# Norms applied at the eviction, a regrouped scan, and matmuls ordered by kind in a two-block model kernel

**Profile.** How to read it: one execution, slowest core, us unless ns; L and a number is a source line. 1 busy time by engine, 2 the same in 40 slices (tenths; PEclk the granted TensorE clock), 3 DMA queues, 4 the chain that set the end, 5 groups by cost and what they waited for, 6 DMA issues and landing times.

```text
span 3150.1 us, 59658 instructions
## 1 busy us (share of the span) xinstructions
PE 2956.9 (94%) x24352; PEld 2878.0 (91%) x24352; DVE 981.2 (31%) x1520; ACT 1307.0 (41%) x1472; POOL 2287.0 (73%) x925
## 2 busy tenths in 40 slices
PE   6889998988999998899899988999999999999998
PEld 6889997687999997799899888999999999999998
DVE  1202446212000002320269899230402204042421
ACT  4355361144444333334444455334343433434333
POOL 5567740064888883388778844889898998999995
PEclk9999998588999999799999999999999999999999
DMA  6345430043555552155444454546455565656653
GB/s 231 121 145 170 155 106 14 1 136 105 188 185 190 193 190 94 54 174 198 158 162 176 177 195 187 201 173 227 174 210 205 191 225 182 227 180 220 226 192 115
DMA packets 85671, 523.87 MB, mean 166 GB/s; under 512 B 8657, under 2 KB 23121, under 8 KB 24402
## 3 DMA queue, kind: packets, MB, share of 16 engines
q1 hardware_dynamic: 68258, 489.12, 44.2%
q10 hardware_dynamic: 17328, 33.56, 2.9%
HBM read 503.77 MB, written 18.87 MB: 166 GB/s over the span
## 4 chain that ended last, share of the span: by engine, by line
POOL 46%; issue 39%; PE 13%; POOLq 1%; DVE 1%; ACT 0%; DVEq 0%; ACTq 0%
POOL wlo L364 46%; PE banks L1142 13%; POOLq L363 0%; POOLq L358 0%; DVE T L695 0%; DVE dec L843 0%; DVE at__83 L851 0%; DVE qkv L809 0%; ACT expr L540 0%; DVE ycv L799 0%; ACT L441 0%; ACT whi L387 0%; ACT T L432 0%; DVE ycv L797 0%; ACT rstd L440 0%
## 5 line engine op out<-in xcount | busy, mean ns | idle before, releaser
L364 POOL TENSOR_TENSOR wlo<-raw,whi 128x1024 fp32r<-128x1024 f32 x920 | 2282.4, 2498 | 808.1 <-ACT whi L387 806.1
L1142 PE MATMUL banks<-xhi,whi 128*128 128x256 f32 x5568 | 1562.8, 281 | 86.9 <-issue 43.9
L1142 PE MATMUL banks<-xlo,whi 128*128 128x256 f32 x5568 | 1553.4, 279 | 0.0
L1142 PE MATMUL banks<-xhi,wlo 128*128 128x256 f32 x5568 | 1552.7, 279 | 0.0
L387 ACT ACTIVATE whi<-raw 128x1024 fp32r<-128x1024 f32 x920 | 953.7, 1059 | 884.2 <-PE banks L1142 869.8
L1142 PEld LDWEIGHTS banks<-xhi,whi 128*128 128x128 f32 x5568 | 1057.7, 190 | 98.5 <-issue 52.0
L1142 PEld LDWEIGHTS banks<-xlo,whi 128*128 128x128 f32 x5568 | 1058.4, 190 | 0.2
L1142 PEld LDWEIGHTS banks<-xhi,wlo 128*128 128x128 f32 x5568 | 1056.2, 190 | 0.0
L1142 PE MATMUL banks<-hid_lower,whi 128*128 128x256 f32 x2048 | 568.5, 278 | 0.0
L1142 PE MATMUL banks<-hid_upper,whi 128*128 128x256 f32 x1536 | 426.9, 278 | 5.7 <-DVE hid_lower L1121 5.3
L1142 PE MATMUL banks<-hid_upper,wlo 128*128 128x256 f32 x1536 | 426.7, 278 | 0.0
(11 more groups left out here) (292 smaller groups left out, 1709.0 us busy)
## 6 DMA issues: line engine op xcount, KB each, us to landing
raw<-in_w_exp SPq DMA_DIRECT2D x256, 1024.0 KB, 4.8
raw<-in_w_in SPq DMA_DIRECT2D x132, 1024.0 KB, 4.9
raw<-in_w_out SPq DMA_DIRECT2D x32, 1024.0 KB, 4.9
raw<-in_w_br SPq DMA_DIRECT2D x16, 1024.0 KB, 4.8
raw<-in_w_q SPq DMA_DIRECT2D x16, 1024.0 KB, 4.9
gates<-gst ACTq DMA_DIRECT2D x16, 1024.0 KB, 4.2
gch<-gates ACTq DMA_DIRECT2D x7, 2048.0 KB, 12.7
raw<-in_w_kv SPq DMA_DIRECT2D x8, 1024.0 KB, 8.7
```

What stands on the lines that cost most here:

```text
L364: pool.tensor_tensor(wlo[:, s, :, :], raw[:, j, h * HALF:(h + 1) * HALF, :], whi[:, s, :, :].bitcast(F32), ALU.subtract).then_inc(lo_ready, 1)
L1142: return nc.tensor.matmul(o, lhsT, rhs, start=start, stop=stop, **k)
```

**Timings so far.**

| | before |
|---|---|
| median time | 3158.0 us |
| profiled execution: its own time, its span | 3151.86 us, 3150.1 us |
| TensorE busy | 2956.9 us (94%) |
| GpSimd busy | 2287.0 us (73%) |
| ScalarE busy | 1307.0 us (41%) |
| VectorE busy | 981.2 us (31%) |
| mean granted TensorE clock | 0.957 |

**Task.**

```python
def rmsnorm(x, g):
    y = xf * lax.rsqrt(jnp.mean(xf * xf, axis=-1, keepdims=True) + EPS)
    return y * g
# first block
h = rmsnorm(x, ln_g);  proj = h @ w_in                # gMLP, delta rule, cross attention
m = rmsnorm(mem, mem_norm_g);  mk, mv = jnp.split(m @ w_mem_kv, 2, axis=-1)
def step(state, inp):                                 # 4 chunks of 64 tokens, 8 heads
    v_new = val_c - jnp.einsum('bhid,bhde->bhie', kcd_c, state)
    o_c = jnp.einsum('bhid,bhde->bhie', qg_c, state) + jnp.einsum('bhij,bhje->bhie', ai_c, v_new)
    state = state * jnp.exp(gl_c)[..., None, None] + jnp.einsum('bhid,bhie->bhde', kd_c, v_new)
x = rmsnorm(x + mixed @ w_out, final_g)
# second block
h = rms_norm(x, norm_mix_gain);  x = x + hybrid_mixer(h, w_in_2, ...)   # ends in merged @ w_out_2
h = rms_norm(x, norm_ffn_gain);  x = x + peer_ffn(h, w_query, sub_keys, expert_u, expert_v)
return rms_norm(x, norm_final_gain)
```

**Modification.** The projections read values times the norm's weights, without 1/rms; VectorE multiplies by 1/rms when it evicts a unit (`normed_unit`). The sums of squares run between units of the following segment. Behind the two output projections each residual tile is split into `bhi` and `blo` as soon as its unit is evicted, and the next segment starts from these; from the second segment on (or the experts) the kernel uses a normalised copy that is made beside the units. Behind the first block two norms follow each other: their roots come from two sums, `T16` (squares) and `sq2` (squares weighted by the gain). The order of the second input projection's units changes so that the first 16 are evicted by VectorE. The first `residual_tiles` below is ScalarE's, the second VectorE's.

```diff
+            def residual_tiles(u0, gain, second=None):
+                for u in range(OUT_UNITS):
+                    conv_unit(0, u0, u + 1)
+                    act.wait_ge(evac[u % 2], (u0 + u) // 2 + 1)
+                    act.activation(bhi[:, u, :], X[:, u, :], ACT.Copy, scale=gain(u)).then_inc(sg("res_hi"), 1)
+                    if second is not None:
+                        act.activation(sq2[:, u, :], X[:, u, :], ACT.Square, scale=second(u))
+                    act.activation(T16[:, u, :], X[:, u, :], ACT.Square).then_inc(sg("res_sq"), 1)
...
+            def residual_tiles(n, u0, gain):
+                for u in range(OUT_UNITS):
+                    dve.wait_ge(pe_half, 2 * (u0 + u) + 2)
+                    dve.tensor_tensor(X[:, u, :], unit_ps[:, u % 2, 0:S], X[:, u, :], ALU.add).then_inc(evac[u % 2], 1)
+                    dve.wait_ge(sg("res_hi"), KT * n + u + 1)
+                    dve.scalar_tensor_tensor(blo[:, u, :], X[:, u, :], gain(u), bhi[:, u, :].bitcast(F32), ALU.mult, ALU.subtract
+                                             ).then_inc(sg("res_lo"), 1)
+            def normed_unit(u0, u, dst, by, scale=None):
+                dve.wait_ge(pe_half, 2 * (u0 + u) + 2)
+                src = unit_ps[:, u % 2, 0:S]
+                if scale is None:
+                    ins = dve.tensor_tensor(dst, src, by[:], ALU.mult)
+                else:
+                    ins = dve.scalar_tensor_tensor(dst, src, scale, by[:], ALU.mult, ALU.mult)
+                ins.then_inc(evac[u % 2], 1)
...
-            norm(0, mem_in, G_MEM, T16, 0)
-            segment(U_KV, 4, into(mk))
-            segment(U_KV + 4, 4, into(mvf))
...
-            norm(1, X, G_LN, T16, 1)
...
+            lower(L_MEM, T16, mem_hi, mem_lo)
+            dve.wait_ge(norm_std, N_MEM + 1)
+            for u in range(KV_UNITS):
+                normed_unit(U_KV, u, (mk, mvf)[u // 4][:, u % 4, :], rstd)
...
+                if u in (4, 5):
+                    dve.wait_ge(norm_std, N_X + 1)
+                    scale_tiles(range(8 * (u - 4), 8 * (u - 3)), X, lambda k: gain_col(G_LN, k), rstd_x, T16, lin_src)
```

The matmuls of a half unit on TensorE, before and after (`fresh` marks the first two units of a segment, or the first one, whose activations are being split; they wait for them by quarters):

```diff
-                    pe.wait_ge(lo_ready, u * 2 + (2 * j + h + 1))
                     for k in range(HALF):
...
-                        mm(oo, a, hi[:, x, :], start=first, stop=False)
-                        mm(oo, a, lo[:, x, :], start=False, stop=False)
-                        z = mm(oo, b, hi[:, x, :], start=False, stop=last)
+                    pe.wait_ge(hi_ready, u * 2 + (2 * j + h + 1))
+                    for k in range(HALF):
+                        upper_x(k)
+                        mm(oo, whi[:, s0 + h, k, :], hi[:, tile(k), :], start=opens and k == 0, stop=False)
...
+                    if fresh is not None:
+                        with_lower_w(False)
+                        z = with_lower_x(closes)
+                    else:
+                        with_lower_x(False)
+                        z = with_lower_w(closes)
```

The start, with the loads in another order and the norm sums behind the first units, and the two segments behind the first block, on TensorE:

```diff
-            pe.wait_ge(cst_in, 16 * 7)
-            norm_sums(0)
-            segment(U_KV, KV_UNITS, ready=0)
+            unit(U_KV, mem_hi, mem_lo, split(L_MEM))
+            pe.wait_ge(cst_in, 16 * 6)
+            norm_sums(N_MEM, src=mem_sq)
+            for u in range(1, 4):
+                unit(U_KV + u, mem_hi, mem_lo)
+            pe.wait_ge(norm_std, N_MEM + 1)
+            norm_sums(N_X)
+            for u in range(4, KV_UNITS):
+                unit(U_KV + u, mem_hi, mem_lo)
...
-            residual_segment(2, U_OUT, ready=2)
-            norm_sums(3)
-            segment(U_IN2, 16, ready=3)
+            residual_tiles(0, U_OUT, split(L_MIXED), True)
+            segment(U_IN2, 16, False, bhi, blo, tiles(0), lambda: tile_sums(0, range(12, KT), True))
+            segment(U_IN2 + 16, 16, fresh=split(L_IN2))
...
-            residual_segment(4, U_OUT2, ready=5)
-            segment(U_Q, OUT_UNITS, ready=6)
+            residual_tiles(1, U_OUT2, split(L_MERGED))
+            segment(U_Q, OUT_UNITS, False, bhi, blo, tiles(1), lambda: tile_sums(1, range(12, KT)))
```

```diff
+            def clear(bank, rows=slice(0, P)):
+                mm(bank[rows], ones[CHUNK:CHUNK + 1, rows], vn[0][CHUNK:CHUNK + 1, 0:4, :].rearrange("p h n -> p (h n)"), True, False)
...
+            for t in range(TT):
+                for b in range(2):
+                    for rows_ in halves:
+                        clear(val[t][:, b * 512:(b + 1) * 512], rows_)
+            for t, rows_ in ((1, halves[1]), (1, halves[0]), (0, halves[1]), (0, halves[0])):
...
+                    z = mm(val[t][rows_, h * P:(h + 1) * P], qt[:, 2 * h + t, rows_], vb[:, 2 * h + t, :], False, first_chunk and last(h))
...
             for cch in range(CHUNKS):
...
-                    pe.wait_ge(sg("state"), cch)
-                for h in range(8):
-                    o = psf[pr, h * P:(h + 1) * P]
-                    z = mm(o, qt[pr, 2 * h + t, pr], vb[pr, 2 * h + t, :], True, cch == 0)
-                    if cch:
-                        z = mm(o, kcd[:, 2 * h + t, pr], st[cch % 2][:, h, :], False, True)
+                    for h in range(8):
+                        if h % 4 == 0:
+                            pe.wait_ge(sg("state"), 2 * (cch - 1) + h // 4 + 1)
+                        z = mm(val[t][pr, h * P:(h + 1) * P], kcd[:, 2 * h + t, pr], st[cch % 2][:, h, :], False, last(h))
...
+                    clear(scan_o)
+                    for h in range(8):
+                        mm(o(h), st[cch % 2][:, h, :], qkv[:, h, cch * CHUNK:(cch + 1) * CHUNK], False, False)
...
                 if cch < CHUNKS - 1:
                     for h in range(8):
-                        z = mm(psf[:, 1536 + h * P:1536 + (h + 1) * P], kd[pr, 2 * h + t, :], vn[pr, h, :])
-                    z.then_inc(sg("ds_mm"), 1)
+                        z = mm(scan_ds[:, h * P:(h + 1) * P], kd[:, 2 * h + t, :], vn[cch % 2][:, h, :])
...
                 for h in range(8):
-                    if cch:
-                        mm(o(h), st[cch % 2][:, h, :], qkv[:, h, cch * CHUNK:(cch + 1) * CHUNK], True, False)
-                    z = mm(o(h), vn[pr, h, :], ait[pr, 2 * h + t, pr], cch == 0, True)
+                    z = mm(o(h), vn[cch % 2][:, h, :], ait[:, 2 * h + t, pr], cch == 0, cch == 0 or h == 7)
```

More of the change, by code:

```diff
@@ L53 @@
 G_MEM, G_LN, G_FINAL, G_MIX, G_FFN, G_OUT = range(6)
+N_MEM, N_X, N_X1, N_X3, N_OUT = range(5)
+L_MEM, L_X, L_MIXED, L_IN2, L_ATT, L_MERGED, L_EXP = range(7)
 def shape_constants():
@@ L331, in stream @@
                         load(src, u0, i, j)
-            for i in range(KV_UNITS // RING):
+            load(ap["w_kv"], U_KV, 0, 0)
+            sp.dma_start(cst[:], ap["consts"]).then_inc(cst_in, 16)
+            load(ap["w_kv"], U_KV, 0, 1)
+            sp.dma_start(X[:], ap["x"]).then_inc(x_ld, 16)
+            sp.dma_start(cw[:], ap["conv"]).then_inc(cst_in, 16)
+            sp.dma_start(wab[:], ap["w_abf"]).then_inc(cst_in, 16)
+            sp.dma_start(small[:, 0:1], ap["dn_g"]).then_inc(cst_in, 16)
+            sp.dma_start(small[:, 1:9], ap["gmlp_ln"]).then_inc(cst_in, 16)
+            sp.dma_start(small[:, 16:48], ap["head_rows"]).then_inc(cst_in, 16)
+            load(ap["w_kv"], U_KV, 0, 2)
+            load(ap["w_kv"], U_KV, 0, 3)
+            for i in range(1, KV_UNITS // RING):
                 for j in range(RING):
@@ L575, in _ @@
[L575 to L585, removed]
@@ L586, in _ @@
-            act.activation(fl[:], fl[:], ACT.Ln, bias=1.0).then_inc(sg("f_ln"), 1)
-            segment(U_IN2 + 32, 48)
+                rsqrt_of(odn_rs[:, :, cols], scan_ss.rearrange("p (h n) -> p h n", h=8), P).then_inc(sg("odn_rs"), 1)
+            for cch in range(CHUNKS):
+                pr = slice(CHUNK * (cch % 2), CHUNK * (cch % 2) + CHUNK)
+                act.wait_ge(sg("vnew_mm"), cch + 1)
+                if cch == 0:
+                    act.wait_ge(sg("vn_zero"), 2)
+                act.activation(vn[cch % 2][pr, 4:8, :].rearrange("p h n -> p (h n)"), val[cch // 2][pr, 512:1024], ACT.Copy
+                               ).then_inc(sg("vnew_late"), 1)
+                if cch:
+                    odn_norm(cch - 1)
+                act.wait_ge(sg("o_out"), cch + 1)
+                act.activation(odn_sq[:, :, cch * CHUNK:(cch + 1) * CHUNK], odn[:, :, cch * CHUNK:(cch + 1) * CHUNK], ACT.Square
+                               ).then_inc(sg("odn_sq"), 1)
@@ new lines, in _, with forget_logs @@
+            for u in range(16):
+                conv_unit(0, U_IN2, u + 1)
+                if u == 0:
+                    x1_roots()
+                if u in (7, 9, 11, 13):
+                    upper_quarter((u - 7) // 2, (lin_src, 8 + (u - 7) // 2 + 1), normed)
+            segment(U_IN2 + 16, 16, into(sga, ACT.Sigmoid))
+            segment(U_IN2 + 32, 16, into(sgb, ACT.Sigmoid))
+            def forget_logs():
+                act.wait_ge(sg("f_in"), 1)
+                step(act.activation(fl[:], fcol[:], ACT.Abs))
```

(129 more changed lines are left out.)

219 lines of the change are left out of this document (121 added, 98 removed).

**Forecast.** The prediction took TensorE's matmul stream to bound the kernel, with the gain in the stages between: norms 57, scan 22 and quarter-wise starts 10 us, 89 us off 3,158, about 3,068 us, range 3,040 to 3,100.

**After the run.** Run time went down by 3.6%.

The changed kernel took 3046.41 us (median of 4 runs, 3041.93 to 3047.07) against 3157.43 us before; the ratio is 0.9644, 95% interval 0.9598 to 0.969. The prediction of 3,068 us with its range of 3,040 to 3,100 held.

What follows compares the result with a forecast made beforehand.

Steps and rivals of the forecast that it cites:

- the reason named in the forecast: Whole kernel: TensorE sets the time, busy 398.88 of 400 us in the undisturbed stream; the gain must come from stages between.
- 22 us forecast: Scan: three rounds of about 25 us shrink to 17 or 18 through eight products of one shape; 22 us counted.
- a better clock: Scan: may give back as much as the some 10 us that opening the banks and the products moved to the front cost.
- 57 us forecast: Four norms that stop TensorE: 45 us of idle and 12 us of clock come back, 57 us.
- 14 us at the start for loading: Start of the kernel: 14 us of the norms' idle time left for loading and splitting, not counted as gain.
- The mechanism that the forecast named: Norms: with the scale at the eviction, projections start on unscaled values while sums and roots run beside them.
- the same pace: Matmul stream: ordering by kind leaves the matmuls, 114 ns each, at their pace; low weights needed later, GpSimd having slack.
- quarter-wise starts: Handovers other than norms and scan: starting quarter-wise gives about 10 us.
- The strongest way to the other side: Stream: if the new order cost 4 ns per matmul, 22,080 would lose 88 us, time staying at 3,157; slower given 0.02.
- forecast of 89 us: Whole kernel: norms 57, scan 22 and quarter-wise starts 10 us, together 89 us off 3,158.

**Why the prediction was right, and which of its terms were not.**

**The main cause.** The change gained 111 us (3157.43 to 3046.41 us), for the reason named in the forecast: TensorE's stream of matmuls sets the time, and the gain came from the stages between, where it had stood idle or run at half clock. The largest single part is the scan. With the old scan put back alone, the stretch from the end of the first input projection to the first output units took 217.4 us instead of 176.4 us, 41.0 us more, as before the change.

**The scan was mis-sized: 22 us forecast, 41 us measured.** The forecast counted three rounds of 17 or 18 us, down from about 25, by the price of products at clock 0.50, 3.78 us for 16 records, and treated a better clock as a thing that might come. The clock did come for most of it: the new rounds take 9.8 to 10.6 us, with 1.95 and 2.02 us for 16 records at clock 1.00, and 3.20 us where it was back at 0.50. TensorE's waits were not what cost the old scan its clock. With these waits filled by extra matmuls TensorE was busy 12.00 of 12 us among the old products and the clock was 0.50 nevertheless; the same stretch became only 6 us shorter. The old products alternate between two kinds, half of them on 64 rows, and ran at 0.50 for nearly the whole scan; the grouped ones on 128 rows had a mean clock of 0.91 over the 40 us of most of the new scan. Whether the rows or the alternation cost the clock, no run here separates. The price of a product is separated: at 1.00 eight grouped products took 2.05 us on 64 rows and 2.02 us on 128, and alternating ones came every 0.36 us, 2.9 us for eight. The Trainium skill's page "TensorE: Matmul & The Clock Gate", Part 1, "What's actually happening", says that the gate follows how busy TensorE has been recently; by the busy time that the profile shows, this case differs. The profile models the ends of matmuls, though, so its busy time can hide gaps between small products.

**The norms: 57 us forecast, 53 to 55 us measured, by another split.** The forecast took the idle time and lost clock of the norms at four places and left 14 us at the start for loading. The start and the first projection gained 29 us, but 14 us of them came from the new order of the matmuls, which the run with the old order gave back; 15 us are left for the two norms there. The two norms behind the first block gained 25 us; the norm before the queries gained 13 us, or 15 us if it is counted at the units right behind it. The mechanism that the forecast named, projections that start on unscaled values while roots run beside them, is smaller: when the second input and the query projection were made to wait for the norm again, and all else stayed, 10.2 and 10.1 us came back. Where two norms followed each other, the larger part, 15 to 17 us, is left for what that run kept: both roots from one pass of sums, and sums that run between units instead of in a row behind the last one. These two were not separated; before the queries, where only the second could act, 2 to 5 us are left.

**The step that failed: "the same pace" for the reordered stream.** It was wrong on both sides. The order by kind waits later for the low half of the weights, and that gained 24 us: with the old order put back alone, TensorE's waits for this half went from 8.2 to 43.6 us, and 14 and 10 us came back at the start and in the expert stage. The forecast had only 10 us for all quarter-wise starts together. On the other side, a busy stream at clock 1.00 has two paces, 113.4 and 117.7 ns a matmul. In the measured execution the stage of the second input projection and the attention took 16 us more than before. By the spacing of the matmuls in the two traces, some 2,600 of them ran at the slower pace there and some 200 before, which is an estimated 11 of the 16 us; the rest stays open. In the profiled one of four other executions of the same program the slower pace ruled in the expert stage too, which took 1555.4 instead of 1514.5 us; the median of the four was 3082.85 us. There the change with the old order of the matmuls was ahead, at 3068.79 us (3064.69 to 3070.81). With pauses of about a microsecond put in at the expert segments, the pace of that stage changed at these pauses and nowhere else in the profiled execution, and six executions lay within 9 us.

**The strongest way to the other side** was named as 4 ns a matmul by the new order. A loss of that size happened for part of the stream, 41 us in the expert stage at worst. That the order brings it is argued and not shown: at the slower pace TensorE ran the expert stage without a break, and the order by kind has fewer waits at which the pace could change; but with the old order parts of the first output, the second input and the query projection went at the slower pace too.

**The sum.** 41 for the scan, about 53 for the norms, 24 for the order, less 16 for the stage with the slower pace, are 102 us against the 105.7 us between the two spans. That the forecast of 89 us came near owes something to errors of opposite sign, which is luck: the scan and the order were too small in it, and the pace was missing.

What stays open: what in a break of the stream decides between 113 and 118 ns. In the run with the pauses, breaks of 1.30 us from start to start were followed by the slower pace and those of 0.80 and 0.90 us by the faster, five times of five each. But the length alone does not decide: the break of 0.84 us before the products with the sub-keys was followed by the slower pace in the measured kernel and by the faster one in the kernel with the pauses, and a break of 0.37 us for GpSimd's low half was followed by the faster pace five times in the measured kernel's expert stage and by the slower one with the old scan. Short weight loads behind the float32 sums did not change it.

**What to carry to other kernels.**

Before a gain is put down to an edit, cut both traces into stages at events that follow the bound engine: of the executions profiled here, four were 32 to 42 us longer in the expert stage, which their edits left as it was but for its first segment in one, because of TensorE's pace there. Small products of different kinds that alternate are to be grouped by kind: grouping alone took a product from 0.36 to 0.24 us at the same clock, and waits for other engines are not the only thing that costs TensorE its clock. And two norms in a row between two projections can cost more by their sums in series than by the wait for the root, 15 to 17 us against 10 us here: see whether one pass of sums serves both, and whether the sums can run between units.

**What the runs showed of the hardware that was not expected.**

A stream of fp32r matmuls of 256 columns with a weight load each, fully busy at granted clock 1.00, goes at 113.4 or at 117.7 ns a matmul. In the expert stage, where this was followed, a pace held for up to 9,900 matmuls and changed only where the stream broke; the same program had 3525 and 3399 matmuls in the same 400 us. The Trainium skill's page "TensorE: Matmul & The Clock Gate", "Back-to-back issue gap", gives N/2.4 + 2.5 ns at the full clock for an isolated matmul, by which 256 columns would take an estimated 109 ns, and says that in a stream with weight loads both operations set the spacing. The traces agree that the stream is not at the isolated value, and show two values.

The granted clock fell from 1.00 (2.4 GHz) to 0.50 (1.2 GHz) among alternating float32 products that the profile shows as 12.00 of 12 us busy. Over the grouped products of the new scan it was 1.00 for the most part, but it fell there too: it was 0.50 from 542 to 544 us, busy 2.00 of 2 us, and 0.91 over 520 to 560 us.
